# Scan stage of a hybrid SSD and attention layer: decay differences and forward weights moved from GpSimd to ScalarE, backward weights to VectorE

### What is the reference?

```python
X = xs * dt[..., None]
a_cs = jnp.cumsum(a, axis=-1)                      # a = dt * a_neg, per head and chunk
decay_to_end = jnp.exp(a_cs[..., -1:] - a_cs)
chunk_states = jnp.einsum("bcsgn,bgrcs,bcsgrp->bcgrpn", bc, decay_to_end, X)
# entering: states carried over the chunks
lmat = jnp.exp(jnp.where(tril, a_cs[..., :, None] - a_cs[..., None, :], -jnp.inf))
cb = jnp.einsum("bclgn,bcsgn->bgcls", cc, bc)
y_diag = jnp.einsum("bgrcls,bcsgrp->bclgrp", cb[:, :, None] * lmat, X)
y_off = jnp.einsum("bclgn,bgrcl,bcgrpn->bclgrp", cc, jnp.exp(a_cs), entering)
y = y_diag + y_off                                 # once forward, once on the flipped sequence, summed
y_l = y_l + d_skip[:, None] * xs
```

### What was edited?

GpSimd's two jobs for the weights go. ScalarE makes the decay differences head by head (Identity with scale -1 and the column as bias, so the sign is turned: the lesser becomes a max, and Exp takes scale -1), and the forward weights head by head (Copy with scale). VectorE makes the backward weights and adds them to the forward ones in one instruction per head. The places in the loops change, too. `w_back` goes; GpSimd keeps the skip part and the gate bias.

```diff
-    LEAST_AT, SUM_AT, WEIGHTS_AT, GATE_AT = (8, 13), (11, 16), (12, 17), tuple(
-        range(12, 12 + KD))
+    FRONT_AT, APART_AT, EXP_AT = (2, 3, 4, 5), (6, 7, 9, 10), (10, 13)
+    SUM_AT, LEAST_AT, WEIGHTS_AT, GATE_AT = (5, 6), (9, 12), (11, 14), tuple(range(12, 12 + KD))
...
         @block.gpsimd
         def _(pool):
-            for c in range(OWN_TILES):
-                for d in range(2):
-
-                    pool.wait_ge(cs_landed[d], 16)
-                    here = sums[d][:, :, c * P:(c + 1) * P]
-                    col = f.cs[:, c, d * SSD_HEADS:(d + 1) * SSD_HEADS]
-                    pool.tensor_tensor(here, here, bcast(col, [(1, SSD_HEADS), (0, P)]),
-                                       ALU.subtract).then_inc(apart, 1)
-
-                pool.wait_ge(cb_masked, 2 * (c + 1))
-                for d, to, done in ((0, w[:, c], w_front), (1, w_back[:], w_back_done)):
-                    if d and c:
-
-                        pool.wait_ge(w_sum, c)
-                    for g in range(GROUPS):
-                        at = slice(g * HEADS_PER_GROUP, (g + 1) * HEADS_PER_GROUP)
-                        h0 = d * SSD_HEADS + g * HEADS_PER_GROUP
-                        pool.tensor_tensor(to[:, at], bcast(cb[:, c, d, g], [(0, HEADS_PER_GROUP), (1, P)]),
-                                           bcast(f.dt[:, c, h0:h0 + HEADS_PER_GROUP], [(1, HEADS_PER_GROUP), (0, P)]),
-                                           ALU.mult).then_inc(done, 1)
-
             pool.wait_ge(skip_landed, 16)
...
         @block.scalar
         def _(act):
+            def front_weights(c, half):
+
+                act.wait_ge(cb_masked, 2 * (c + 1))
+                for h in range(half * HEADS_PER_GROUP, (half + 1) * HEADS_PER_GROUP):
+                    act.activation(w[:, c, h], cb[:, c, 0, half], ACT.Copy, scale=f.dt[:, c, h:h + 1]).then_inc(
+                        w_front, 1)
+
+            def take_apart(c, d):
+
+                act.wait_ge(cs_landed[d], 16)
+                for h in range(SSD_HEADS):
+                    here, at = sums[d][:, h, c * P:(c + 1) * P], d * SSD_HEADS + h
+                    act.activation(here, here, ACT.Identity, bias=f.cs[:, c, at:at + 1], scale=-1.0).then_inc(apart, 1)
+
             def decays(c):
...
-                act.activation(here, here, ACT.Exp).then_inc(w_exp, 1)
+                act.activation(here, here, ACT.Exp, scale=-1.0).then_inc(w_exp, 1)
...
-                if n in LEAST_AT:
-                    decays(LEAST_AT.index(n))
+                if n in FRONT_AT:
+                    front_weights(*divmod(FRONT_AT.index(n), 2))
+                if n in APART_AT:
+                    take_apart(*divmod(APART_AT.index(n), 2))
+                if n in EXP_AT:
+                    decays(EXP_AT.index(n))
...
             def lesser(c):

-                dve.wait_ge(apart, 2 * (c + 1))
+                dve.wait_ge(apart, 2 * SSD_HEADS * (c + 1))
                 forward, backward = both_ways(c)
-                dve.tensor_tensor(forward, forward, backward, ALU.min).then_inc(least, 1)
+                dve.tensor_tensor(forward, forward, backward, ALU.max).then_inc(least, 1)

             def sum_weights(c):

-                dve.wait_ge(w_front, GROUPS * (c + 1))
-                dve.wait_ge(w_back_done, GROUPS * (c + 1))
-                dve.tensor_tensor(w[:, c], w[:, c], w_back[:], ALU.add).then_inc(w_sum, 1)
+                dve.wait_ge(w_front, SSD_HEADS * (c + 1))
+                for h in range(SSD_HEADS):
+                    at = SSD_HEADS + h
+                    dve.scalar_tensor_tensor(w[:, c, h], cb[:, c, 1, h // HEADS_PER_GROUP], f.dt[:, c, at:at + 1],
+                                             w[:, c, h], ALU.mult, ALU.add).then_inc(w_sum, 1)
```

More of the change, by code:

```diff
@@ L1402, in stage_ssd @@
         cb = sb("cb", [P, OWN_TILES, 2, GROUPS, P])
-        w, w_back = sb("w", [P, OWN_TILES, SSD_HEADS, P]), sb("w_back", [P, SSD_HEADS, P])
+        w = sb("w", [P, OWN_TILES, SSD_HEADS, P])
         inner, off = sb("inner", [P, 2, WIDTH]), sb("off", [P, 2, WIDTH])
@@ L1417, in stage_ssd @@
                  "z_landed", "masks_landed", "skip_landed", "cb_done", "cb_masked", "apart", "least",
-                 "w_exp", "w_front", "w_back_done", "w_sum", "w_done", "xw_done", "own_sum", "own_taken", "decayed",
+                 "w_exp", "w_front", "w_sum", "w_done", "xw_done", "own_sum", "own_taken", "decayed",
                  "inner_done", "y_off", "off_done", "y_diag", "skip_done", "y_sum", "y_turned", "y_gated", "squared",
@@ L1423, in stage_ssd @@
          z_landed, masks_landed, skip_landed, cb_done, cb_masked, apart, least,
-         w_exp, w_front, w_back_done, w_sum, w_done, xw_done, own_sum, own_taken, decayed,
+         w_exp, w_front, w_sum, w_done, xw_done, own_sum, own_taken, decayed,
          inner_done, y_off, off_done, y_diag, skip_done, y_sum, y_turned, y_gated, squared,
@@ L1739, in lesser @@
             def lesser(c):
-                dve.wait_ge(apart, 2 * (c + 1))
+                dve.wait_ge(apart, 2 * SSD_HEADS * (c + 1))
                 forward, backward = both_ways(c)
-                dve.tensor_tensor(forward, forward, backward, ALU.min).then_inc(least, 1)
+                dve.tensor_tensor(forward, forward, backward, ALU.max).then_inc(least, 1)
             def sum_weights(c):
-                dve.wait_ge(w_front, GROUPS * (c + 1))
-                dve.wait_ge(w_back_done, GROUPS * (c + 1))
-                dve.tensor_tensor(w[:, c], w[:, c], w_back[:], ALU.add).then_inc(w_sum, 1)
+                dve.wait_ge(w_front, SSD_HEADS * (c + 1))
[3 more added lines that the diff above has]
+                                             w[:, c, h], ALU.mult, ALU.add).then_inc(w_sum, 1)
             def decay_weights(c):
                 dve.wait_ge(w_exp, c + 1)
-                dve.wait_ge(w_sum, c + 1)
+                dve.wait_ge(w_sum, SSD_HEADS * (c + 1))
                 dve.tensor_tensor(w[:, c], w[:, c], both_ways(c)[0], ALU.mult).then_inc(w_done, 1)
```

### What does the profiler show before the change?

How to read it: one execution, slowest core, us unless ns; L and a number is a source line. 1 busy time by engine, 2 the same in 40 slices (tenths; PEclk the granted TensorE clock), 3 DMA queues, 4 the chain that set the end, 5 groups by cost and what they waited for, 6 DMA issues and landing times. The chain is left out here.

```text
span 1032.1 us, 11628 instructions; the slowest of 8 cores (1008.1 to 1032.1 us)
## 1 busy us (share of the span) xinstructions
PE 873.1 (85%) x4389; PEld 638.0 (62%) x4389; DVE 662.1 (64%) x686; ACT 371.2 (36%) x636; POOL 414.4 (40%) x255
## 2 busy tenths in 40 slices
PE   3976999959999999999998476798379999999596
PEld 1375989948888888888887444464234333444285
DVE  1269997332775557755677164987377777777683
ACT  2395565232234433343334111101024444445441
POOL 1337653003254125532345207801315666556440
PEclk9888887868999999999999896877569989999798
DMA  7972222141154324342335587510693634000101
GB/s 219 315 232 79 57 67 62 57 115 44 51 138 123 97 73 123 77 123 76 93 94 141 163 265 255 227 54 0 140 201 105 172 106 127 11 11 6 50 33 41
DMA packets 103107, 114.11 MB, mean 111 GB/s; under 512 B 7273, under 2 KB 88073, under 8 KB 100619
## 3 DMA queue, kind: packets, MB, share of 16 engines
q1 hardware_dynamic: 86187, 96.06, 32.7%
q10 hardware_dynamic: 16864, 17.30, 4.8%
HBM read 88.93 MB, written 24.42 MB: 110 GB/s over the span
## 5 line engine op out<-in xcount | busy, mean ns | idle before, releaser
L1202 DVE SCALAR_TENSOR_TENSOR cm_y<-cm_cells,cols,cm_y 128x2336 f32<-128x2336 f32 x40 | 163.5, 4088 | 1.4
L728 PE MATMUL cm_acc<-h_hi,cm_w_hi 128*128 128x512 f32 (+1 forms) x400 | 151.8, 380 | 10.7 <-DVE first_lo L85 6.9
L729 PE MATMUL cm_acc<-h_lo,cm_w_hi 128*128 128x512 f32 (+1 forms) x400 | 149.9, 375 | 0.0
L2279 DVE TENSOR_REDUCE at_top<-at_ps_max 128x2 f32<-128x1024 f32 (+1 forms) x80 | 85.5, 1113 | 58.2 <-PE at_ps_max L2146 57.7
L2235 ACT ACTIVATE at_prob<-at_ps_s 128x512 f32<-128x512 f32 x144 | 80.6, 597 | 112.8 <-PE at_ps_s L2126 111.7
L1143 POOL TENSOR_TENSOR cm_w_lo<-cm_w_raw,cm_w_hi 128x1024 fp32r<-128x1024 f32 x27 | 97.7, 3617 | 24.4 <-ACT cm_w_hi L1011 22.7
L2082 POOL TENSOR_TENSOR at_sum_pool<-at_sum_pool,at_prob 128x1024 f32<-128x1024 f32 x32 | 77.6, 2424 | 69.0 <-ACT at_prob L2235 67.7
L730 PE MATMUL cm_acc<-h_hi,cm_w_lo 128*128 128x512 f32 (+1 forms) x280 | 103.4, 369 | 0.0
L728 PEld LDWEIGHTS cm_acc<-h_hi,cm_w_hi 128*128 128x128 f32 x400 | 77.7, 194 | 24.8 <-DVE first_lo L85 7.3
L729 PEld LDWEIGHTS cm_acc<-h_lo,cm_w_hi 128*128 128x128 f32 x400 | 77.8, 195 | 12.1
L2173 PE MATMUL at_ps_o<-at_prob,at_v 128*64 128x512 f32 x288 | 81.2, 645 | 0.0
(11 more groups left out here) (270 smaller groups left out, 2106.8 us busy)
## 6 DMA issues: line engine op xcount, KB each, us to landing
cm_w_raw<-in_w_in_dram SPq DMA_DIRECT2D x27, 512.0 KB, 5.1
ow_xb<-xb_t SPq DMA_DIRECT2D x10, 1280.0 KB, 7.9
xb_t<-cm_y ACTq DMA_DIRECT2D x10, 1152.0 KB, 4.8
staging<-in_ada_w_dram SPq DMA_DIRECT2D x4, 2048.0 KB, 24.5
x_low<-in_x_t_dram SPq DMA_DIRECT2D x4, 2048.0 KB, 21.2
ou_early_raw<-in_w_out_dram SPq DMA_DIRECT2D x16, 512.0 KB, 6.5
first_w<-in_w_in_dram SPq DMA_DIRECT2D x9, 512.0 KB, 4.7
at_k_hi<-k_t SPq DMA_DIRECT2D x8, 576.0 KB, 10.0
```

Of the source, the lines that this page charges most:

```text
L728: pe.matmul(bank, w_hi[:, k], h_hi[:, k, tok:tok + width], start=(k == 0), stop=False)
L729: pe.matmul(bank, w_hi[:, k], h_lo[:, k, tok:tok + width], start=False, stop=False)
L1202: dve.scalar_tensor_tensor(out, src[:, k:k + width], tap, out, ALU.mult, ALU.add).then_inc(done, 1)
L2279: dve.tensor_reduce(top[:, r:r + 2, x:x + 1], pair, AX.X, ALU.max).then_inc(chunk_top, 1)
```

### What were the times without the change?

| what | value |
|---|---|
| time, median of 3 runs | 1027.15 us (1022.09 to 1034.96) |
| profiled execution, its time and span | 1033.88 us, 1032.1 us (core 7, the slowest; cores 1008.1 to 1032.1) |
| busy in the span: TensorE / VectorE / ScalarE / GpSimd | 873.1 / 662.1 / 371.2 / 414.4 us |
| scan stage: first weighed tile (L1703) / last DVE instruction (L1857) start | 597.97 / 727.46 us |
| TensorE starts the transposes of tile 10, after a wait for the block's DMA | 631.48 us |
| VectorE: start of its last wait-ended instruction in the tile loop / of the next one after the loop | 645.95 / 697.72 us |
| first step after the tile loop on VectorE (L1775) | 690.47 us |
| TensorE starts the transposes of tile 8, after a wait for the block's DMA | 620.53 us |
| a gate addition (L1764) from 671.84 us on, with nothing on GpSimd | 1.27 to 1.28 us |

### What was expected?

The chain of waits sets the scan stage's pace, then VectorE from 645.95 us; 4 + 4.6 + 3.5, about 12 us, less 1 to 2 us for ScalarE's queued B copies, gives 1016.5 us, range 1009 to 1025.

### Faster or slower?

New time over old: 0.9911, so faster.

The changed kernel takes 1015.86 us (median of 16 runs, 1009.37 to 1023.66) against 1026.11 us for the kernel before (16 runs, 1020.1 to 1035.89): a ratio of 0.9911, 95% interval 0.9885 to 0.9936, some 9 us less.

A forecast was written before the change was run, and what follows sets the result against it.

The forecast's parts named there:

- The chain at tiles 8 to 12: Scan stage: without VectorE's 7.85 us wait for GpSimd's subtraction, tile 11's transposes come about 4 us earlier.
- ScalarE's queue: Deduction of 1 to 2 us from the gain, for ScalarE's B copies queued behind its 96 new instructions.
- the estimate of 3 to 5: ScalarE's 16 small activations after the sums land at 628.4 us: 0.2 to 0.3 us each, 3 to 5 us.
- the 2 to 3 forecast: Gain at tile 11: about 4 us from the shorter waits, less 1 to 2 us for ScalarE's queued B copies.
- The sums of the weights out of the full stretch: VectorE's weight sums, 3.5 us each, move to tiles 5 and 6 into a DMA wait; 4.6 us leave its full stretch.
- GpSimd silent: VectorE's min and gate additions are no longer stretched by GpSimd's work: another 3 to 4 us gained.
- the first term: The shorter chain of waits in the scan stage, tile 11's transposes earlier: about 4 us.
- Moving the differences to ScalarE: ScalarE makes the differences in 16 small activations, so tile 11's transposes follow tile 10's at once, about 4 us earlier.
- the first 4 us: The gain claimed for tile 11's transposes following tile 10's at once on TensorE, first part of the sum.
- The stages behind only start earlier: Stages after the scan stage: claimed to start earlier and otherwise not change; no gain of their own in the sum.
- The forecast way to a slower kernel: Tiles 9 and 10: activations of 0.4 us or more hold B copies back over 10 us; time about 1030 us.

### Why was the prediction right?

The forecast was 1016.5 us with a range of 1009 to 1025; 1015.86 us was measured. That the two are so close is in part luck: one term was forecast too high by about as much as the others were too low.

The main cause of the gain is that VectorE, the limit of the tile loop from tile 12 on, was relieved there twice over: its two sums of weights left the stretch, and GpSimd's work, which had stretched VectorE's instructions, fell from 42.8 us in the loop to between 3.8 and 5.8. The loop is measured on VectorE, from its weighing of tile 2 (the copy of a tile's X part out of PSUM, times its decay) to its first step after the last tile, as the median of 8 cores. With the changed kernel's sums put back at tiles 11 and 14 it grew from 79.8 to 86.2 us; with GpSimd given its old amount of work on a scratch tile, for which nothing in the loop waits, it grew to 88.4 us; before the change it was 89.8 us. The span of the middle core, over all runs, says the same more weakly: 1006.5 us with the change, 1011.6 and 1012.7 with the one or the other put back, 1015.9 before.

These 6.4 and 8.6 us are not shares of the 10.0 us. The sums that were put back are the new ones, 8.6 us of work where the old ones took 5.0, and GpSimd's work also stretched the second of the new groups (7.64 us in place of 4.29), which the kernel before does not have. The rows of the two kernels give the shares (medians of 8 cores): tile 11 is weighed 1.9 us earlier; from there to the end of the loop VectorE's own instructions are 9.3 us shorter (the sums 5.0, the gate instructions 3.8, the first product with the decays 0.5), and its waits 1.2 us longer (4.8 in place of 3.6).

**The chain at tiles 8 to 12: about 4 us at tile 11, less 1 to 2 us for ScalarE's queue. The wait was found rightly, its worth was put too high.** VectorE's wait of 7.85 us for GpSimd's subtraction fell to 0.28 us, and tile 11 was transposed directly behind tile 10. But tile 11's weighing came only 1.9 us earlier (38.4 against 40.3 us after tile 2's). ScalarE's row of 16 differences took 4.79 us, at the upper end of the estimate of 3 to 5, and held TensorE at tile 10 for 3.18 us on core 0. And its queue was mis-sized: the Exp came behind two more such rows and a table load of 1.28 us, ended at 645.7 us, and kept VectorE waiting 3.02 us for the decays and TensorE 4.82 us at tile 13. Tile 12 is weighed 2.8 us earlier, but one of the sums of weights, 2.3 us or more, stood in front of it before. With the longer waits taken off, about 0.7 us are left of the 2 to 3 forecast.

A row of 16 differences at 4.79 us is 0.30 us an instruction. The Trainium skill, ScalarE: Activation LUTs, section What ACT_TABLE_LOAD costs, gives 280 ns + 0.833 ns a column for an activation with a pointer bias and an overlap of about 93 ns back to back: an estimate of 0.39 us for 128 columns and 0.29 us from one to the next, and the trace agrees (386 to 419 ns each, 0.30 us apart).

**The sums of the weights out of the full stretch: 4.6 us. Right in direction and mechanism; the new instructions were taken too cheap.** A group of 16 takes 4.28 us, not 3.5. That cost next to nothing, since both groups lie in front of tile 8, whose block does not land before 620.8 us: tile 8 is weighed 2.8 us later than before, but tile 9 7.5 us earlier, and with the groups put back late tile 10 came only 0.3 us sooner. The old sums were worth 5.0 us (median), as GpSimd had stretched the first of them, which took between 2.3 and 3.9 us.

**GpSimd silent: 3 to 4 us. Right in size, but not by its own sum.** The forecast's rows give 2.1 us for the seven gate additions (1.58 to 1.28 us each); the rest was to come from the min. The additions lost 2.2 us (11.1 to 8.9 us). But the min was counted twice: the stretched one, 3.97 us, stood in the chain ahead of the Exp and was in the first term already, and the second min took only 2.32 us before the change too. What filled the gap was not named: the first gate instruction went from 2.38 to 0.74 us and the first product with the decays from 2.85 to 2.29. Nor is GpSimd's silence complete: on five of the eight cores the min runs beside the skip products and takes 2.8 to 3.8 us instead of 2.3.

A part of the stretch from tile 12 on is no longer VectorE's: where it did not wait before, it now waits 1.8 us (median of 8 cores, 0 to 2.4). On core 0 it waits 2.25 us before one state addition, for a TensorE that ran its eight products in 6.61 instead of 3.67 us at a granted clock of 0.56 of full speed, near the lower of its two levels (1.2 of 2.4 GHz).

**Moving the differences to ScalarE: forecast as the source of the first 4 us, and not needed.** With them left on GpSimd and the rest of the change made, the loop took 78.5 us and the kernel 1011.1 us (4 runs), no worse than the whole change: tile 11 came 3.7 us later, but from there on VectorE did not wait at all. With the weights left on GpSimd and the rest of the change made, the loop took 85.8 us and the kernel 1020.0 us. Shifting the first min by one tile and the first Exp by two in the kernel before, with no work moved at all, gave 1.5 us of the loop and no change of the time beyond the noise.

**The stages behind only start earlier. Right within 1 us.** From the end of the loop to the end of the scan stage it is 31.7 us against 30.6, and from there to the end of the kernel 303.6 us against 304.6 (medians of 8 cores). So the 10.0 us of the loop stand beside 9.4 us of the middle core's span and the some 9 us of the ratio of 0.9911.

The forecast way to a slower kernel, small activations of 0.4 us or more whose queue holds back the B copies (ScalarE's copies for which TensorE's transposes wait) by 10 us, came about in small: 0.30 us each, and a wait of 4.82 us.

What stays open: the 1011.1 us of the kernel with the differences left on GpSimd rest on four runs and a loop only 1.3 us shorter than after, with the ranges of the cores overlapping; whether it is really faster than the whole change is not shown. The earlier places of the second min and of the products with the decays were not tested alone. The loop and its parts are read from one execution of each kernel.

### What carries over to other kernels?

Before moving work off an engine, find the stretch in which the engine that takes it is full and the one in which it waits for a transfer: here 16 small instructions that take 4.3 us in place of one of 2.3 us were a gain, since they went into a wait for DMA; put back into the full stretch, two such rows made the loop 6.4 us longer. An engine whose results nobody waits for can still set the time: look in the groups for one shape on VectorE that takes different times (1.28 and 2.92 us here), and see what GpSimd did at that moment. When the receiver's queue also feeds TensorE, as ScalarE's copies do here, a row of small instructions in it is a wait for everything behind; test each half of a move by itself.

### What did the runs show of the hardware?

VectorE and GpSimd took turns rather than shared, where VectorE's instruction read two operands from SBUF. In the kernel before, GpSimd started a product of 1.9 us at 631.97 us and VectorE its min at 632.04 us: the min took 3.97 us, which is the 1.83 us until GpSimd was done plus 2.14 us, near its own 2.29 us, and GpSimd's next product took 3.9 us (the two are one row here):

```profile
631.97 5.80 POOL L1502 TENSOR_TENSOR ow_w<-ow_cb,own_cols 128x1024 f32<-128x1024 f32 x2
```

In all these runs only VectorE's instructions that read two operands from SBUF, and the gate's TENSOR_SCALAR (0.74 us alone, 2.38 us beside GpSimd), were stretched; the weighing, which reads from PSUM, took 1.21 us beside GpSimd and 1.22 us without it. The Trainium skill, SBUF — State Buffer, section Who interferes with whom, states this as an exclusive lock on a port pair, for which a VectorE instruction with two SBUF inputs contends with GpSimd and which the one that comes second waits out for the whole instruction. The trace agrees with this rule: 1.83 us of waiting and 2.14 us of work. What had not been expected is how a row of small instructions pays. Of the 32 weight instructions of the changed kernel with GpSimd kept busy, core 3, one took 3704 ns and the median 346 ns (tile view: min/median/max):

```profile
L1769 DVE SCALAR_TENSOR_TENSOR ow_w<-ow_cb,own_cols,ow_w x32: 339/346/3704, 605.5 to 618.1; 128x128 f32<-128x128 f32 x32
```

GpSimd's subtraction of 3.73 us beside it began at 611.15 us. The row of 16 stood still once, for one whole GpSimd instruction, and then ran at its own pace: 7.64 us in place of 4.29.
